# Query blocks c and 15-c on core c, a new prologue, and the gate's product taken from PSUM in the upper key tiles

**Trace summary.** The page is one execution under the profiler, slowest core; times in us unless marked ns, Lnnn a source line. Parts: engine busy times, 40 slices in busy tenths (PEclk is TensorE's granted clock), DMA queues, the critical chain, the costliest instruction groups (busy, mean ns, idle before and its releaser), DMA issues.

```text
span 618.4 us, 11502 instructions; the slowest of 8 cores (609.3 to 618.4 us)
## 1 busy us (share of the span) xinstructions
PE 580.5 (94%) x4321; PEld 544.2 (88%) x4321; DVE 415.5 (67%) x741; ACT 322.5 (52%) x565; POOL 328.2 (53%) x319
## 2 busy tenths in 40 slices
PE   7896699999999999999999989998999999999995
PEld 7886698897898988989889777998899999999994
DVE  3755578888677686776857598676766776654442
ACT  5744356554454544645444364464767666544430
POOL 5437496665454554535534238463988889700000
PEclk9999699999999999999999997999999999999997
DMA  7999413315033250322403132484687656316601
GB/s 197 247 251 227 112 35 105 109 49 156 18 103 86 56 151 18 103 86 61 110 1 80 24 129 76 130 273 136 187 260 231 211 186 183 116 58 202 194 19 68
DMA packets 34886, 78.02 MB, mean 126 GB/s; under 512 B 5904, under 2 KB 14608, under 8 KB 34704
## 3 DMA queue, kind: packets, MB, share of 16 engines
q1 hardware_dynamic: 34832, 77.30, 42.5%
HBM read 65.34 MB, written 1.05 MB: 107 GB/s over the span
## 4 chain that ended last, share of the span: by engine, by line
PE 55%; DVE 13%; issue 10%; POOL 9%; ACT 5%; DMA 5%; SPq 0%; POOLq 0%; DVEq 0%; ACTq 0%
PE proj L137 7%; PE proj L138 7%; PE proj L139 7%; PE turned L137 5%; PE turned L138 5%; PE turned L139 5%; DVE keep L1179 4%; DMA w_raw<-in_w_qkv 3%; PE turned L1624 2%; PE z L137 2%; PE z L138 2%; PE z L139 2%; POOL gate L682 2%; PE y_acc L1642 2%; POOL w_raw L688 1%
## 5 line engine op out<-in xcount | busy, mean ns | idle before, releaser
L1179 DVE TENSOR_TENSOR_SCAN keep<-keep 128x257 f32<-128x257 f32 (+1 forms) x135 | 103.7, 807 | 2.4
L682 POOL TENSOR_TENSOR gate<-keep,gate 128x512 f32<-128x512 f32 (+1 forms) x71 | 81.3, 1145 | 0.0
L807 POOL TENSOR_TENSOR up_lo<-up_raw,up_hi 128x1024 fp32r<-128x1024 f32 x28 | 68.0, 2436 | 20.9 <-ACT up_hi L1048 20.5
L889 ACT ACTIVATE keep<-z 128x512 f32<-128x512 f32 (+1 forms) x71 | 40.8, 574 | 68.9 <-PE z L1600 57.4
L137 PE MATMUL proj<-x_hi,wkv_hi 128*128 128x256 f32 x256 | 74.7, 292 | 0.0
L138 PE MATMUL proj<-x_lo,wkv_hi 128*128 128x256 f32 x256 | 72.1, 282 | 0.0
L139 PE MATMUL proj<-x_hi,wkv_lo 128*128 128x256 f32 x256 | 72.1, 282 | 0.0
L679 POOL COPY carry<-keep 128x2 f32<-128x2 f32 (+1 forms) x71 | 13.6, 192 | 104.9 <-DVE keep L1179 104.9
L1185 DVE TENSOR_TENSOR att_lo<-turned,att_hi 128x512 fp32r<-128x512 f32 x64 | 43.0, 672 | 16.7 <-ACT att_hi L899 16.6
L138 PE MATMUL turned<-g_lo,wd_hi 128*128 128x256 f32 x176 | 49.5, 281 | 0.0
L139 PE MATMUL turned<-g_hi,wd_lo 128*128 128x256 f32 x176 | 49.5, 281 | 0.0
(11 more groups left out here) (326 smaller groups left out, 1974.2 us busy)
## 6 DMA issues: line engine op xcount, KB each, us to landing
up_raw<-in_w_up SPq DMA_DIRECT2D x30, 512.0 KB, 4.9
wd_raw<-in_w_down SPq DMA_DIRECT2D x16, 704.0 KB, 5.6
k_t<-k_tmp SPq DMA_DIRECT2D x64, 128.0 KB, 2.4
x_raw<-in_x_tiles SPq DMA_DIRECT2D x28, 256.0 KB, 2.8
up_raw_more<-in_w_up SPq DMA_DIRECT2D x14, 512.0 KB, 4.2
w_raw<-in_w_qkv SPq DMA_DIRECT2D x24, 256.0 KB, 4.8
x_tok<-in_x_tokens SPq DMA_DIRECT2D x12, 512.0 KB, 3.7
wo_raw<-in_w_o SPq DMA_DIRECT2D x8, 512.0 KB, 3.6
```

The costliest lines, as they stand in the source:

```text
L682: pool.tensor_tensor(g, m["keep"][0:r, n % RING, 0:w, 1:TW + 1], g, ALU.mult).then_inc(weighted, 1)
L807: pool.tensor_tensor(m["up_lo"][:, i % 4], up_raw(i).rearrange("p (k f) -> p k f", k=KD), m["up_hi"][:, i % 4].bitcast(F32), ALU.subtract) ...
L889: act.activation(m["keep"][0:r, n % RING, 0:w, 0:TW], zz, ACT.Sigmoid, scale=-1.0).then_inc(keep_done, 1)
L1179: s = dve.tensor_tensor_scan(back, back, back, 1.0, ALU.mult, ALU.bypass)
```

**Timings so far.**

- median of 2 runs: 624.6 us (619.58 and 629.61)
- the profiled execution's own time: 620.32 us
- its span, slowest core (7): 618.4 us; the others 609.3 to 616.8
- PE busy: 580.5 us (94%), 4321 matmuls
- DVE busy: 415.5 us (67%)
- ACT, POOL busy: 322.5 us (52%), 328.2 us (53%)
- granted TensorE clock, cores: 0.981 to 0.991
- DMA: 78.02 MB; 197, 247, 251 and 227 GB/s in the first four slices of 15.5 us, then 112 and 35
- chain that ended last: PE 55%, DVE 13%, issue 10%, POOL 9%, ACT 5%, DMA 5%

**Computes.**

```python
h = rmsnorm(x, norm1_g); proj = h @ w_in              # 512 + 3*512 + 256 columns
z = q @ k.T * 64 ** -0.5;  mask = s_idx < t_idx       # strictly causal
log_1m = where(mask, log_sigmoid(-z), 0)
tail = cumsum(log_1m, reverse=True) - log_1m          # from the last key back
att = where(mask, exp(log_sigmoid(z) + tail), 0);  y_b = att @ v
y_a = u * (sgu_w @ rmsnorm(v_a) + sgu_b)              # causal 128-token chunks, 4 heads
y_c = pool_mixer(p)                                   # trailing windows 2, 4, 8, 16
x = x + rmsnorm_per_head([y_a, y_b, y_c]) @ w_o
z = rmsnorm(x, norm2_g) @ w_up;  zc = causal_conv3(z) # 2 * 2816 columns
x = x + (silu(g) * u) @ w_down;  out = rmsnorm(x, final_g)
```

**Modification.** Core c now owns the 128-token blocks c and 15-c, each with two halo tokens (2 x 130 columns, 260 in place of 258). Key tiles are those of the sequence itself, the same on all cores. Since block c lies in the first 1024 tokens on every core, the upper four key tiles are visited by block 15-c alone: a unit there has two heads of one block in place of one head of two, so there are 4 units in place of 8, and one AV product set per head of half as many matmuls. The own tokens are no longer a key tile: their x (2 x 146 columns) and the 128 tokens ahead of each block are loaded and split apart from tile 7, and v of the gating group is projected for four chunks in place of three. All projections of own tokens come ahead of the loop; half jobs for the next tile begin with the first unit of each tile, and the last tile has none. The mask by a matmul and -1e30 is gone; the running product is restarted at the query's own key by a second operand (`here`). Halo queries (32 rows) have their scores and scans in a unit of their own, and their attention is put in two extra columns of each block, so the halo's own product with v is gone. In the upper tiles ScalarE writes the gate's sigmoid back to the PSUM bank and VectorE forms the product from there; in the lower tiles GpSimd does it from SBUF as before.

```diff
+BW = HALO + P
+NBLK = 2
+OWN = NBLK * P
+TOK = NBLK * BW
+NHALO = NBLK * HALO
+TW = 256
 NT = S // TW
 BPT = TW // P
 PADW = 16
...
+HALF = NT // 2
+HALO_UNIT = ()
+UNITS = [(T, heads) for T in range(NT - 1, -1, -1)
+         for heads in [HALO_UNIT, *([(2 * p, 2 * p + 1) for p in range(NHB // 2)] if T >= HALF else [(h,) for h in range(NHB)])]]
...
+EXTRAS = [("p", 0), ("p", 1), ("u", 0), ("u", 1), ("v", 0), ("v", 1)]
+NUP = 4
+
+W_Q, W_UP, W_CTX, W_K, W_V, W_END = 0, 8, 16, 20, 28, 36
...
+def half_jobs(n):
+
+    T, s = step_in_tile(n)
+    if not T:
+        return []
+    some = [[0, 1], [2, 3], [4, 5], [6], [7]][s] if T >= HALF else [s] if s < 8 else []
+    return [(4 * (NT - T) + a // 2, a % 2) for a in some]
...
+def weighed_in_bank(n):
+
+    return UNITS[n][0] >= HALF
...
+            def bring_carry(n):
+
+                if n == 0:
+                    pool.wait_ge(carry_ready, 1)
+                    pool.wait_ge(w_split, W_END)
+                    pool.wait_ge(q_moved, 64)
+                if carry_from(n):
+                    pool.wait_ge(carried, carry_from(n))
+                if n >= RING:
+                    pool.wait_ge(weighted, n - RING + 1)
+                pool.tensor_copy(carry_col(n), carry_of(n)).then_inc(carry_in, 1)
...
             def weigh(n):
 
-                T, h = UNITS[n]
                 r, w = rows(n), parts(n)
                 pool.wait_ge(scan_done, n + 1)
-                pool.tensor_copy(m["carry"][0:r, h, 0:w], m["keep"][0:r, n % RING, 0:w, 0]).then_inc(carried, 1)
+                pool.tensor_copy(carry_of(n), m["keep"][0:r, n % RING, 0:w, 0]).then_inc(carried, 1)
+                if weighed_in_bank(n):
+                    return
                 pool.wait_ge(gate_done, n + 1)
+                pool.wait_ge(carry_in, n + 1)
                 g = m["gate"][0:r, n % RING, 0:w]
                 pool.tensor_tensor(g, m["keep"][0:r, n % RING, 0:w, 1:TW + 1], g, ALU.mult).then_inc(weighted, 1)
...
                 act.activation(m["keep"][0:r, n % RING, 0:w, 0:TW], zz, ACT.Sigmoid, scale=-1.0).then_inc(keep_done, 1)
+                if weighed_in_bank(n):
+                    act.activation(zz, zz, ACT.Sigmoid).then_inc(gate_done, 1)
+                    return
                 if n >= RING:
                     act.wait_ge(turned_done, n - RING + 1)
                 act.activation(m["gate"][0:r, n % RING, 0:w], zz, ACT.Sigmoid).then_inc(gate_done, 1)
...
+            def sum_squares_x(X):
+
+                i = SQ_TILES.index(X)
+                dve.wait_ge(xsq_done, XQ * (i + 1))
+                if i:
+                    dve.wait_ge(stat_done, i)
+                dve.tensor_reduce(m["x_sum"][:, 0:x_width(X)], x_squares(X)[:].rearrange("p k t -> p t k"), AX_X, ALU.add).then_inc(x_summed, 1)
...
             def scan(n):
-                T, h = UNITS[n]
+                T, heads = UNITS[n]
                 r, w = rows(n), parts(n)
+                if n == FIRST[T]:
+                    dve.wait_ge(here_ready, NT - T)
                 dve.wait_ge(keep_done, n + 1)
-                if T == NT - 1 or (h == NHB and T == NT - 2):
-                    dve.wait_ge(carry_ready, 1)
-                else:
-                    dve.wait_ge(carried, UNITS.index((T + 1, h)) + 1)
+                dve.wait_ge(carry_in, n + 1)
                 keep = m["keep"][0:r, n % RING]
-                dve.tensor_copy(keep[:, 0:w, TW], m["carry"][0:r, h, 0:w]).then_inc(carry_in, 1)
-                dve.wait_ge(carry_in, n + 1)
-                for b in range(w):
-                    back = keep[:, b][:, ::-1]
-                    s = dve.tensor_tensor_scan(back, back, back, 1.0, ALU.mult, ALU.bypass)
+                start = m["here"] if heads else m["halo_here"]
+                for x in range(w):
+                    back, before = keep[:, x, 0:TW][:, ::-1], keep[:, x, TW:TW + 1]
+                    if heads and T < HALF and part_block(n, x) == 1:
+                        s = dve.tensor_tensor_scan(back, back, back, before, ALU.mult, ALU.bypass)
+                    else:
+                        s = dve.tensor_tensor_scan(back, back, start[:, ::-1], before, ALU.mult, ALU.add)
                 s.then_inc(scan_done, 1)
+
+            def weigh(n):
+
+                r, w = rows(n), parts(n)
+                dve.wait_ge(scan_done, n + 1)
+                dve.wait_ge(gate_done, n + 1)
+                if n >= RING:
+                    dve.wait_ge(turned_done, n - RING + 1)
+                zz = z[n % 2][0:r, 0:w * TW].rearrange("p (b t) -> p b t", b=w)
+                dve.tensor_tensor(m["gate"][0:r, n % RING, 0:w], zz, m["keep"][0:r, n % RING, 0:w, 1:TW + 1], ALU.mult).then_inc(weighted, 1)
 
             def low_att(r):
...
             def scores(n):
-                T, h = UNITS[n]
-
-                pe.wait_ge(k_moved, 64 * (2 * (NT - 1 - T) + (2 if h == NHB else h // 4 + 1)))
+                T, heads = UNITS[n]
+
+                pe.wait_ge(k_moved, 64 * (2 * (NT - 1 - T) + 2))
                 if n == 0:
                     pe.wait_ge(q_moved, 64)
                 if n >= 2:
-                    pe.wait_ge(gate_done, n - 1)
+                    if weighed_in_bank(n - 2):
+                        pe.wait_ge(weighted, n - 1)
+                    else:
+                        pe.wait_ge(gate_done, n - 1)
                 zz = z[n % 2]
-                if h < NHB:
-                    for b in range(BPT):
-                        out, own = zz[:, b * TW:(b + 1) * TW], slice(HALO + b * P, HALO + (b + 1) * P)
-                        diag = T == NT - 1
-                        pe.matmul(out, m["q_t"][:, h, 0, own], k_t[T % 2][:, h], start=True, stop=False)
-                        mm = pe.matmul(out, m["q_t"][:, h, 1, own], k_t[T % 2][:, h], start=False, stop=not diag)
-                        if diag:
-                            mm = pe.matmul(out, ident_bf, m["mask"][:, b * TW:(b + 1) * TW], start=False, stop=True)
+                if heads:
+                    for x in range(2):
+                        h, b = part_head(n, x), part_block(n, x)
+                        out, own = zz[:, x * TW:(x + 1) * TW], slice(b * BW + HALO, (b + 1) * BW)
+                        for a in range(2):
+                            mm = pe.matmul(out, m["q_t"][:, h, a, own], k_t[T % 2][:, h], start=a == 0, stop=a == 1)
                 else:
-                    out, diag = zz[0:2 * NHB, 0:TW], T == NT - 2
-                    if diag:
+                    if n == 0:
                         pe.wait_ge(q_halo_ready, 2)
-                    for hh in range(NHB):
+                    for h in range(NHB):
                         for a in range(2):
-                            mm = pe.matmul(out, q_halo(hh, a), k_t[T % 2][:, hh], start=hh == a == 0, stop=hh == NHB - 1 and a == 1 and not diag)
-                    if diag:
-                        mm = pe.matmul(out, ident_bf[:, 0:2 * NHB], m["halo_mask"][:], start=False, stop=True)
...
             def multiply_v(i):
-                r, half = SUMS[i]
-                T, h = UNITS[r]
+                r, h = SUMS[i]
+                T, heads = UNITS[r]
                 pe.wait_ge(att_split, r + 1)
                 pe.wait_ge(v_split, 2 * (NT - T))
                 if i:
                     pe.wait_ge(y_added, i)
-                else:
-                    pe.wait_ge(taken, len(EXTRAS))
-                v = v_t[T % 2]
+                out, att = y_acc[:, 0:TOK], m["att"][:, r % 2]
                 for c in range(BPT):
-                    if h < NHB:
-                        both, cols = v[:, c, h].rearrange("p a e -> p (a e)"), slice(c * TW, (c + 1) * TW)
-                        pe.matmul(y_acc[:, 0:TW], both, m["att_hi"][:, r % 2, cols], start=c == 0, stop=False)
-                        mm = pe.matmul(y_acc[:, 0:TW], both, m["att_lo"][:, r % 2, cols], start=False, stop=c == BPT - 1)
+                    both = v_t[T % 2][:, c, h].rearrange("p a e -> p (a e)")
+                    if len(heads) == 2:
+                        mm = pe.matmul(two(out), both, att[:, :, 2 * c + heads.index(h)], start=c == 0, stop=c == BPT - 1)
                     else:
-
-                        mm = pe.matmul(y_acc[0:4 * NHB], m["att_halo"][:, T % 2, c].rearrange("p a q -> p (a q)"),
-                                       v[:, c, 4 * half:4 * half + 4].rearrange("p h a e -> p (h a e)"), start=c == 0, stop=c == BPT - 1)
+                        for a in range(2):
...
+            def project_context(j):
+
+                pe.wait_ge(q32_done, 2 + j)
+                out = extra_bank["v", j]
+                for k in range(KD):
+                    pe.wait_ge(w_split, W_CTX + k // 2 + 1)
+                    if j:
+                        pe.wait_ge(xlo_done, XQ + k // KQ + 1)
+                    for b in range(2):
+                        mm = split_products(pe, out[:, b * 256:(b + 1) * 256], [(*v_tokens(2 * j + b, k), m["wc_hi"][:, k], m["wc_lo"][:, k])],
```

(158 more changed lines are left out.)

1028 lines of the change are left out of this document (520 added, 508 removed).

**Outcome.** The kernel now needs 4.3% more time.

The changed kernel takes 647.9 us (median of 11 runs) where the one before takes 620.7 us (10 runs): 1.0433 times, interval 1.0406 to 1.0459, 4.3% slower. The profiled execution took 645.8 us, its slowest core (1) 644.0 us. In some executions the cores of one die show a lower granted clock and take some per cent longer; ratios and their intervals leave these out, medians of times do not.

What follows compares the result with a forecast made beforehand. PE was taken as the limit in the attention loop, busy 39.3 of 40 us. Savings of 27 (attention work), 9 (earlier loop start) and 8.6 (value matmuls), less 4 given back, made 40 off 624: 584 us, range 570 to 602.

Steps and rivals of the forecast that it cites:

- The prologue: Ahead of the attention loop: about 12 MB (52 us) or matmuls worth 57 us; loop start at 66 us, 9 earlier.
- the sum: In the upper tiles: units fall from 8 to 4, each with 1.3 us of attention work, 21 us saved over four tiles.
- 27 us of attention work: In the loop: halved upper units 21, mask matmuls 1.9 and halo AV products 6 saved, less 2 for an added halo unit.
- 8.6 of value matmuls moved out: In the loop: the gating group's 72 value matmuls, 8.6 us, are already done in the prologue.
- 3 back: In the last tile: no projections remain under its DVE-bound units, estimated to cost 3 us.
- The strongest way to slower: Prologue stretched 25 us or more, and held PSUM banks stalling upper-tile scores: 638 us; slower had chance 0.04.
- Given back: Last tile without projections, 3 us, and columns 258 to 260 in output and up products, 1 us: 4 us lost.

**Why the prediction was wrong.**

**The outcome.** The change was forecast to save 40 us (584 us) and costs 27 (647.9 against 620.7 us, 1.0433). The main cause is the prologue, all that runs ahead of the attention loop. Counted to the first sigmoid, the loop starts at 114.2 us in place of 75.5, and the 15.6 us that the loop gains do not pay for it.

**The prologue, the step that failed.** It was sized as 12 MB at 235 GB/s or 57 us of matmuls, whichever ends later, and the loop's start put at 66 us, 9 us earlier. It is 38.7 us later. Both sizes were short, and neither counts the time in which engines wait for one another. Up to the first sigmoid 19.29 MB pass in place of 16.01, and at 169 GB/s in place of 212. 235 GB/s is near the best slices of the old prologue (247, 251, 227), not its mean. The weights and the three x tiles alone make 12.7 MB; the q move (an on-chip copy of q, 2.1 MB), the k moves, the next tile's x and the token tiles come on top. TensorE is busy 79.3 us, not 57, in part at half clock (mean granted clock 0.87 against 0.93), and idle 34.9 us, where it was idle 16.5 of 75.5. The load queue, ScalarE and VectorE each wait in their own order: ScalarE 9.5 us for the own tokens' RMS, with no load issued from 32 to 41 us; the V weights 7.4 us for the issue of the q move; the second k job (half of a tile's projected keys) for the one k buffer. The keys, projected second before, now come behind u, p, v and two more x tiles: their second job is scaled at 93.2 us in place of 55.3.

**The last part of the delay.** TensorE starts the first scores at 100.5 us, 28.1 us later than before, of which 20.4 us are more busy time and 7.7 more idle time. The other 10.6 us of the 38.7 lie between these scores and the first sigmoid. The squares of the next key tile's tokens are loaded last and stand ahead of the sigmoid on ScalarE, and TensorE waits 10.75 us for the inverse RMS made from them. With these squares and ScalarE's copy of the own RMS moved earlier, on top of another order of loads, that wait fell to 0.5 us and the kernel took 639.9 us, 9 less than with the order of loads alone (1.0236 times the kernel before). The gain is not larger because TensorE then waited 14.8 us for the V weights.

**How far that is shown.** With the preceding tokens and v of the gating group left out (v set to 1), the first sigmoid comes 12 us earlier and the kernel takes 2.2% less. TensorE's busy time ahead of its first scores fell by 13 us with it and its idle time stayed, so whether the 96 matmuls or the 2.1 MB count is open. Further orders (V weights ahead of the second k job, the q move at 43 us in place of 79) moved TensorE's wait from the V weights to the k move and then to the K weights, with the first sigmoid never before 103 us. With the V weights ahead of the second k job, those two waits out of the way and the loop's transposes one unit later, the kernel takes 1.0071 times the kernel before (0.9996 to 1.0146). So about 12 us of the start go with v of the gating group and about 8 with the two waits (first sigmoid at 106.8 us in the mean of the cores, in place of 115.2); the two were not taken out together, and how the rest of the 38.7 splits between the own x tile, loaded apart from the last key tile's, and waits that orders did not remove was not settled.

**The loop, half right.** TensorE is the limit, and the upper tiles (the first four that the loop visits) shrank by what its attention work predicts: from about 38.3 us to 31.5, 6.8 us each, where the sum gave about 6. The rest was to be a loop of 263 us (27 us of attention work, 8.6 of value matmuls moved out, 3 back); it is 280.1. Of the missing 17 us 15 are a wait that the forecast did not look for: TensorE transposes a tile's inverse RMS in the very unit in which VectorE spreads it, where the kernel before did so one unit later. With the transposes and their copy one unit later, and nothing else changed, the loop takes 264.9 us and the kernel 634.1, 1.0139 times the kernel before (1.0035 to 1.0243). That this is so near the 263 is in part luck: in that run two of the lower tiles still take 44.1 and 40.7 us, where about 37.4 was to be had, and the last tile takes 24.6 us, 8 less than before. The 4.5 and 5.5 us that TensorE stood in the two lower tiles cost more than themselves, as it ran at a granted clock of 0.52 for the next 6 us, that is mostly at 1.2 GHz. The Trainium skill, page "TensorE: Matmul & The Clock Gate", section "HAM oscillation — how this bites in real kernels", says that a kernel whose matmuls wait for data falls back to the slow clock and pays again when work resumes; the trace agrees.

**The strongest way to slower.** The prediction named a prologue stretched by 25 us or more, from the added x tiles and a first unit that waits for every weight, together with stalls of the PSUM bank held through scan and product. It gave a slower kernel 4 chances in 100. The first half came true; the second did not. With the gate's product back on GpSimd the kernel takes 1.0367 times the kernel before (1.0210 to 1.0524), and an upper tile 31.9 us against 31.6.

**Given back.** 4 us were counted for a last tile without projections and the wider columns. The last tile is shorter, 24.6 us in place of 32.6: before, it still held 36 projection matmuls of 512 columns, which the changed kernel does earlier. What follows the loop takes 2.5 us more.

**What to carry to other kernels.**

Size a prologue by every byte that moves before the first unit, on-chip moves too, at the rate that the old prologue reached with its waits (that alone gives 91 us of the 114.2 here), and then follow each in-order queue to what it waits for. What the first unit needs through a chain (project, scale, split, move) stood near the front in the kernel before, with independent projections behind it; no run here restores that order in full, so what it is worth stays open. Look past the first matmul of a loop too: here work for the next tile stood ahead of the first unit's sigmoid and held it. When a loop's steps per tile are cut, check how many steps lie between a producer and the busiest engine that reads it.

**What the runs showed of the hardware.**

The issues of the k moves (128 KB each) on SyncE took 0.59 to 0.61 us each. The third and fourth of the q move (520 KB each) took 2.43 and 2.38 us and the two weight loads right behind them 2.29 and 2.17, so the four q moves held the queue for 7.4 us.

VectorE's sum over eight chunks of x squares, read with a stride, took 3.77 us for 2048 elements per partition (1.84 ns each); a contiguous one of 1024 took 1.20 us (1.17 ns each).

The scan with a second operand in SBUF takes 734 ns (median) in the upper tiles and at most 1402, that with the same operand twice 726 ns and at most 1849 in the lower tiles. The longest one starts together with a GpSimd instruction:

```profile
262.50 1.85 DVE L1323 TENSOR_TENSOR_SCAN keep<-keep 128x256 f32<-128x256 f32 x1
262.52 1.29 POOL L745 TENSOR_TENSOR x_lo<-x_raw,x_hi 128x512 fp32r<-128x512 f32 x1
```
The Trainium skill, page "SBUF — State Buffer", section "Who interferes with whom", says that a VectorE instruction with two SBUF inputs and a GpSimd instruction that reads SBUF block each other; this scan agrees with it, though no run here takes GpSimd away from the lower tiles. The gate's product put back on GpSimd in the upper tiles left the scans there as they were, a median of 736 ns and at most 1403.
